# Attention in a fused decoder layer: the order of its units, and value products once per branch

**Trace summary.** The page is one execution under the profiler, slowest core; times in us unless marked ns, Lnnn a source line. Parts: engine busy times, 40 slices in busy tenths (PEclk is TensorE's granted clock), DMA queues, the critical chain, the costliest instruction groups (busy, mean ns, idle before and its releaser), DMA issues.

```text
span 1281.7 us, 14037 instructions
## 1 busy us (share of the span) xinstructions
PE 1206.4 (94%) x4800; PEld 610.1 (48%) x4800; DVE 429.2 (33%) x1375; ACT 270.9 (21%) x618; POOL 137.9 (11%) x122
## 2 busy tenths in 40 slices
PE   7999999998989999999998999999898999999883
PEld 3444555675644444645544444444343444444331
DVE  4210341256634200426652232333222323223216
ACT  2101123336640100502301111111111111111112
POOL 1000000000000000000011221221211222222110
PEclk9999999999999999999999999999998999999997
DMA  9211231630000524240478999999999999999975
GB/s 350 86 66 36 66 105 66 230 131 2 2 1 1 209 96 164 99 159 33 154 267 331 328 384 393 386 389 385 398 387 399 389 397 395 390 401 395 398 257 197
DMA packets 71790, 298.75 MB, mean 233 GB/s; under 512 B 10082, under 2 KB 17378, under 8 KB 47024
## 3 DMA queue, kind: packets, MB, share of 16 engines
q1 hardware_dynamic: 55664, 255.09, 49.9%
q0 software_dynamic: 16064, 42.87, 12.2%
HBM read 280.94 MB, written 32.51 MB: 245 GB/s over the span
## 4 chain that ended last, share of the span: by engine, by line
PE 84%; DVE 5%; DMA 5%; issue 3%; ACT 3%; SPq 0%; DVEq 0%; POOLq 0%; ACTq 0%
PE proj L1238 24%; PE proj L813 13%; PE outp L1246 12%; PE proj L1046 4%; PE proj L1069 4%; PE tran L1222 3%; PE proj L1113 3%; PE proj L916 2%; PE proj L1135 2%; PE proj L926 2%; DMA sum_rows<-ysb,scur 2%; PE tran L783 2%; DMA xg<-x_rows,gidx 2%; PE tran L989 1%; PE outp L1006 1%
## 5 line engine op out<-in xcount | busy, mean ns | idle before, releaser
L1238 PE MATMUL proj<-wgu,xgT 128*64 128x512 f32 (+1 forms) x1024 | 335.8, 603 | 11.7 <-issue 9.0
L1238 PEld LDWEIGHTS proj<-wgu,xgT 128*64 128x64 f32 (+1 forms) x1024 | 130.7, 164 | 184.6 <-issue 182.4
L813 PE MATMUL proj<-ring,xT 128*128 128x512 f32 (+1 forms) x448 | 186.0, 571 | 2.6 <-DMA ring<-in_w_in 1.7
L1246 PE MATMUL outp<-wdown,eactT 128*64 128x512 f32 (+1 forms) x512 | 173.6, 607 | 3.2 <-ACT eactT L1649 1.8
L813 PEld LDWEIGHTS proj<-ring,xT 128*128 128x128 f32 x448 | 84.4, 193 | 90.2 <-issue 84.4
L1246 PEld LDWEIGHTS outp<-wdown,eactT 128*64 128x64 f32 (+1 forms) x512 | 63.2, 165 | 79.3 <-issue 76.6
L2189 DVE TENSOR_TENSOR eact<-egate,proj 128x256 f32<-128x256 f32 x45 | 19.0, 421 | 223.5 <-ACT egate L1643 223.5
L712 POOL DMA_INDIRECT sum_rows<-ysb,scur x46 | 72.9, 1584 | 163.5 <-DVE ysb L2177 84.9
L706 POOL DMA_INDIRECT xg<-x_rows,gidx x47 | 48.8, 1038 | 336.0 <-DVE snext L2085 133.8
L1643 ACT ACTIVATE egate<-proj 128x256 f32<-128x256 f32 x45 | 17.3, 384 | 296.9 <-PE proj L1238 296.9
L2177 DVE TENSOR_SCALAR ysb<-outp,wcur 128x512 f32<-128x512 f32 x46 | 34.5, 751 | 120.4 <-PE outp L1246 120.4
(11 more groups left out here) (327 smaller groups left out, 1195.3 us busy)
## 6 DMA issues: line engine op xcount, KB each, us to landing
wgu<-in_w_gate SPq DMA_DIRECT2D x64, 1024.0 KB, 26.6
wgu<-in_w_up SPq DMA_DIRECT2D x64, 1024.0 KB, 32.6
wdown<-in_w_down SPq DMA_DIRECT2D x64, 1024.0 KB, 31.7
ring<-in_w_in SPq DMA_DIRECT2D x5, 2048.0 KB, 15.6
ring<-in_w_xkv SPq DMA_DIRECT2D x4, 2048.0 KB, 8.1
ring<-in_w_out SPq DMA_DIRECT2D x2, 2048.0 KB, 13.9
ring<-in_w_xq SPq DMA_DIRECT2D x2, 2048.0 KB, 12.6
ring<-in_w_xo SPq DMA_DIRECT2D x2, 2048.0 KB, 8.0
```

The lines of the kernel that those rows point to most:

```text
L813: last = mm(pp[b][:, 0:W_COLS[c]], xT[:, k, t * P:(t + 1) * P], w[:, k, :], start=(k == 0), stop=(k == KD - 1))
L1238: last = mm(hps[rows, :], xgT[:, k, rows], gu[SLOT_OF[i]][:, :, k, :], start=(k == 0), stop=(k == KD - 1))
L1246: last = mm(yps[m][rows, :], eactT[:, k, rows], wdown[SLOT_OF[i]][:, k, m * 512:(m + 1) * 512], start=(k == 0), stop=(k == 1))
```

**Timings so far.**

| | us |
|---|---|
| median of 3 runs | 1284.25 (1283.15 to 1289.12) |
| the profiled execution's own time | 1283.59 |
| its span, first to last instruction | 1281.7 |
| first score product of this stage starts at | 282.3 |
| first output projection after it starts at | 372.1 |
| PE busy in the stretch 283 to 373 | 78.2 |
| DVE busy in it | 54.5 |
| ACT busy in it | 58.3 |
| granted TensorE clock in it | 1.00 |

**Computes.**

```python
m_s = (kpos <= t[:, None, None])[:, :, None]
s_s = jnp.einsum('bqghd,bgqnld->bghqnl', qrb, k_sel).astype(jnp.float32) * scale
p_s = jax.nn.softmax(jnp.where(m_s, s_s, NEG).reshape(...), axis=-1)
o_s = jnp.einsum('bghqnl,bgqnld->bqghd', p_s, v_sel)
...
s_w = jnp.einsum('bqghd,bkgd->bghqk', qrb, k_win).astype(jnp.float32) * scale
p_w = jax.nn.softmax(jnp.where(m_w, s_w, NEG), axis=-1)
o_w = jnp.einsum('bghqk,bkgd->bqghd', p_w, v_win)
o = gb[..., 0:1] * o_c + gb[..., 1:2] * o_s + gb[..., 2:3] * o_w
```

**Patch.** The units are ordered by pair, then branch, then query block, so that q runs 0, 1, 2, 3 through one branch before the other branch begins. The value product is issued once per branch, after the transposes of the first unit of the next branch: for each key block k and each head one matmul over all queries from block k on (512, 384, 256 or 128 columns), and the compressed branch's product over 512 columns at once. The transposed probabilities of a whole branch are kept, in two sets. The set of the odd branches lies in two separate places, so its copies are two instructions. The load of the first layer norm's parameters shares memory with it, and is issued after the last value product.

```diff
-ATT = [(pr, q, br) for pr in range(NH // 2) for q in range(TT) for br in range(2)]
+ATT = [(pr, q, br) for pr in range(NH // 2) for br in range(2) for q in range(TT)]
...
-    PT = [at(f"PT{b}", [P, 2, T], F32, O_E + b * 4 * KB) for b in range(4)]
+    PT_both = at("PT_both", [P, 2, TT, T], F32, O_E)
+    PTs = [[PT_both[:, i] for i in range(2)],
+           [at(f"PT{i}", [P, TT, T], F32, o)[:, :, :] for i, o in enumerate((O_DOWN, O_D + 8 * KB))]]
...
-            pool.wait_ge(score_done, SCORE.no("hid", 1) + 1)
+            pool.wait_ge(outp_done, OUTP.no("nsa", NH // 2 - 1) + 1)
             load_norm(lng, 1)
...
-        def att_pv(n):
-
-            pr, q, br = ATT[n]
-            if n % (2 * TT) == 0:
+        def att_pv(branch):
+
+            pr, br = divmod(branch, 2)
+            if br == 0:
                 take("o", OUTP, outp_free, ("nsa", pr))
-            pe.wait_ge(pt_copied, n + 1)
+            pe.wait_ge(pt_copied, TT * (branch + 1))
             o = op[OUTP.no("nsa", pr) % 2]
-            g, cols = 2 * pr // HPG, slice(q * P, (q + 1) * P)
-            heads = [(2 * pr + i, o[ND * i:ND * i + ND, cols]) for i in range(2)]
+            g = 2 * pr // HPG
+            heads = [(2 * pr + i, i, o[ND * i:ND * i + ND, :]) for i in range(2)]
             if br == 0:
-                for h, dst in heads:
-                    mm(dst, vcmp[:, h % HPG, g, :], pcT[:, g, cols], start=True, stop=False)
-            for k in range(q + 1):
-                for h, dst in heads:
-                    last = mm(dst, vsw[:, br, k, g * ND:(g + 1) * ND], PT[n % 4][:, h % 2, k * P:(k + 1) * P],
-                              start=False, stop=(br == 1 and k == q))
-            last.then_inc(pv_done_at(n)[0], 1)
+                for h, i, dst in heads:
+                    mm(dst, vcmp[:, h % HPG, g, :], pcT[:, g, :], start=True, stop=False)
+            for k in reversed(range(TT)):
+                for h, i, dst in heads:
+                    last = mm(dst[:, k * P:T], vsw[:, br, k, g * ND:(g + 1) * ND], PTs[branch % 2][i][:, k, k * P:T],
+                              start=False, stop=(br == 1 and k == 0))
+            last.then_inc(pv_done_at(branch)[0], 1)
...
-            if n >= LAG + 1:
-                att_pv(n - LAG - 1)
+            if n >= LAG + 1 and (n - LAG) % TT == 0:
+                att_pv((n - LAG) // TT - 1)
...
-                if m >= 4:
-                    act.wait_ge(*pv_done_at(m - 4))
-                nc.scalar.activation(PT[m % 4][:, :, cols], tp2[:, :, cols], ACT.Copy).then_inc(pt_copied, 1)
+                branch, q = divmod(m, TT)
+                if branch >= 2 and q == 0:
+                    act.wait_ge(*pv_done_at(branch - 2))
+                if branch % 2 == 0:
+                    nc.scalar.activation(PT_both[:, :, 0:q + 1, q * P:(q + 1) * P],
+                                         tp2[:, :, cols].rearrange("p b (k t) -> p b k t", k=q + 1), ACT.Copy).then_inc(pt_copied, 1)
+                else:
+                    for i in range(2):
+                        last = nc.scalar.activation(PTs[1][i][:, 0:q + 1, q * P:(q + 1) * P], part(q + 1)(tp[i]), ACT.Copy)
+                    last.then_inc(pt_copied, 1)
```

More of the change, by code:

```diff
@@ L533, in chunk_used, with pv_done_at @@
         return proj_done, PROJ.no(*last) + 1
-    def pv_done_at(n):
-        pr, i = divmod(n, 2 * TT)
-        return (outp_done, OUTP.no("nsa", pr) + 1) if i == 2 * TT - 1 else (pv_done, (2 * TT - 1) * pr + i + 1)
+    def pv_done_at(branch):
+        pr, br = divmod(branch, 2)
+        return (outp_done, OUTP.no("nsa", pr) + 1) if br else (pv_done, pr + 1)
     block = ctx.enter_context(nc.Block())
```

**Forecast.** Took the three-engine chain, not busy TensorE (78 of 90 us), as the bound; 2 us saved, 15 for the chain, 2 for split copies, less 1 to 2 for a smoother start, gave 1300 us, range 1290 to 1309.

**Outcome.** Change in run time: +2.1%.

| | before | after |
|---|---|---|
| median, us | 1284.3 | 1310.92 |
| runs, us | 1283.15 to 1289.12 | 1309.34 to 1317.44 |
| span of the profiled execution, us | 1281.7 | 1308.7 |
| first output projection starts at, us | 372.1 | 392.6 |
| mean granted clock over the span | 0.987 | 0.973 |

The changed kernel takes 1.0211 times as long (95% interval 1.0194 to 1.0229). The output projection, which follows the attention stage, starts 20.5 us later (392.6 - 372.1), so that much of the loss is made by the stage's end, and some 6 us behind it. In the profiled executions the stage's first scores started at 281.3 us after the change and at 282.3 before, so that the stage itself is 21.4 us longer. Positions and durations inside a kernel are read from one profiled execution of each.

A forecast was written before the change was run, and what follows sets the result against it.

The forecast's parts named there:

- a chain through three engines: Attention stage: scores, VectorE maxima, ScalarE exponentials and copy precede the next transposes; 12.6 us per branch, 25.3 per pair against 21.5.
- its four terms: One branch after its four-block scores: 3.4 us to next transposes, 1.7 transposes and scores, 2.9 round trip, 4.7 to next four-block scores.
- fewer, wider matmuls save about 2 us: Value products on TensorE: same columns in fewer instructions, about 6.0 us per pair instead of 6.5, giving back 2 us in all.
- the granted clock stays where it was: Attention stage: durations were taken at the full granted clock seen before the change, with no term for a fall.
- the chain costs 16 us: Attention stage: 15 us over four pairs, plus 2 for split copies, less 1 to 2 for a smoother start.
- the round trips: Attention chain: 25.3 us per pair against 21.5 now, 15 us more over four pairs.
- the split copies of odd branches: Copies of odd branches, now two instructions: about 0.5 us each branch, adding 2 us.
- a smoother start: Attention stage's start: expected to take 1 to 2 us off the added time.
- the rest simply shifts with the stage's end: Everything after the attention stage: bound to the stage's end and shifts with it.
- the late load of the norm's parameters costs nothing: First layer norm's parameters: land in 9 us and are needed 17 us after the stage, so cost nothing.
- VectorE and ScalarE catch up during the block: Rival, attention stage: TensorE then never waits for copies, ending near 1276 us; faster by over 0.5% was given 7%.

**Why the prediction was right in its main mechanism and wrong in its size.**

**The outcome and its main cause.** The change made the kernel 26.6 us slower (1284.3 to 1310.9). The main cause is where it puts the value product: one block of 2.3 to 3.2 us of TensorE ahead of the next four-block scores, on the chain that VectorE and ScalarE wait for, while the turns that had a value product to fill them now have none. The attention stage ended 20.5 us later (its successor starts at 392.6 instead of 372.1). With the same matmuls, copies, buffers and order of units, and the block moved to where TensorE waits for a copy, the stage ended only 1.2 us later than before (373.3), and the kernel took 1291.7 us. The other 6 us are lost behind the stage, and their cause stays open.

**That the change makes the kernel slower, on a chain through three engines: right.** The prediction followed one branch along scores, maxima, exponentials, copy and transposes, and got 12.6 us per branch against 10.7 (its four terms add up to 12.7). At full clock, in a run of the changed kernel with extra matmuls in its waits, it measured 12.4 (six branches in 74.34 us). With the order of the units changed alone it is 11.2, and the lumped block brings the rest; with the new order and the block in the other place it is 10.6.

**That fewer, wider matmuls save about 2 us: right in kind, and worth nothing.** The block took 2.3 us without and about 3.2 us with the compressed branch's part, where 2.6 and 3.4 were reckoned; that is about 5.5 us a pair against 6.5, or 4 us over the four pairs. The kernel got slower all the same, since the block lies on the chain.

**That the granted clock stays where it was: wrong, and the largest term that failed.** The prediction noted a full clock in this stage and took all durations from it, so that a fall of the clock stood at nothing in its sum. In the changed kernel TensorE waits 2.3 to 3.0 us once per branch, and seven times the granted clock fell to half with the end of the wait or up to 1.8 us behind it, for 3.4 us and at the end 6.9 us, in which TensorE had work (at 302.4 to 306.0 it was 0.53, with TensorE busy for 3.55 of 3.60 us). Before, the longest wait for a copy was 1.1 us and there was no fall. The Trainium skill, "TensorE: Matmul & The Clock Gate", section "HAM oscillation — how this bites in real kernels", describes a like pattern, a loop in which bursts of matmuls alternate with waits for DMA and each burst starts throttled, and advises to rearrange the loop so that TensorE is kept busy. The traces agree in the main: seven falls here, four of them a little after the burst's start, and one when the block was moved into the wait. The size: six branches took 80.09 us instead of 74.34, that is 5.75 us, and the end of the last branch ran at half clock too (eight transposes 1.94 us instead of 1.06, the last block 4.13 instead of 2.37), another 2.6 us. So about 8.4 us are the clock's. The stage itself is 21.4 us longer, as it also began 0.9 us earlier, which leaves about 13 us for the chain at full clock.

**That the chain costs 16 us: right in kind, too high.** The sum was 15 us for the round trips, 2 for the split copies of odd branches, less 1 to 2 for a smoother start. At full clock the six branches took 74.34 us against 64.4 before, 3.3 us a pair, where 3.8 and 0.5 for the copies were reckoned. A split copy took 0.66 us where a single one took 0.59, and 1.08 instead of 1.02 for the largest. The smoother start did not come: from the stage's first scores to the second four-block scores it took 16.3 us instead of 14.0. The overpriced chain and the missing clock partly cancelled: 16 us were forecast for the stage, and with the stage's loss alone the kernel would have stayed inside the range of 1290 to 1309.

**That the rest simply shifts with the stage's end: wrong here, and its cause is open.** This is the step that put the time outside the range: some 6 us are lost behind the stage. Up to the down projection of the shared expert, at 671 us, every matmul comes 20.5 us later than before. Its first eight matmuls then fall into a half-clock stretch, which costs 1.5 us. The kernel after, with the same place in the kernel before under it:

```profile
671.49 5.15 PE L1150 MATMUL proj<-ring,sactT 128*128 128x512 f32 x8
```

```profile
651.00 3.68 PE L1148 MATMUL proj<-ring,sactT 128*128 128x512 f32 x8
```

Windows over the expert part, from the first to the last transposes of gathered rows, and two short ones within it, of the kernel after (columns: stretch and its length, busy us of PE, PEld, DVE, ACT and POOL, granted clock, DMA share, GB/s):

```profile
715.80:722.90 7.10, 6.68 (x18) 2.23 (x20) 0.00 (x0) 0.00 (x0) 0.64 (x1) 0.55 1.02 385
...
1241.20:1248.40 7.20, 4.87 (x16) 2.48 (x18) 0.81 (x3) 0.60 (x1) 1.04 (x1) 0.53 0.97 403
```

```profile
689.00:1263.00 574.00, 551.48 (x2118) 252.97 (x2117) 169.11 (x640) 88.44 (x182) 116.93 (x90) 0.98 1.00 381
```

The same of the kernel before:

```profile
667.00:1234.00 567.00, 548.05 (x2116) 251.84 (x2115) 168.65 (x639) 88.32 (x182) 116.97 (x90) 0.99 1.01 384
```

```profile
690.00:693.50 3.50, 3.50 (x5) 1.33 (x5) 0.36 (x3) 0.15 (x1) 0.00 (x0) 0.54 0.57 233
```

After, the part is 7 us longer, and some 2 us of that are won back behind it. TensorE is idle for 22.5 us of it instead of 19.0, and the clock is low for longer: one fall is twice as long (7 us at 716 for 3.5 us at 690), and one near 1241 has no counterpart in this part before. From the output projection to the end, the half-clock stretches add up to 46.0 us after and to 34.2 before. If TensorE had been busy in all of the 11.8 us more, half speed would have cost it 5.9 us, an estimate that comes near the loss. A rival is the stream of weights: the DMA engines are busy throughout in both (shares 1.00 and 1.01, 381 and 384 GB/s), so TensorE's idle time may come from there and the falls of the clock with it. All this was read from one execution of each and is argued, not shown. The kernel before varies in a like way by itself: of 19 executions of it three had a mean granted clock of 0.980 and took 1289.9 to 1290.7 us, and the other sixteen had 0.986 to 0.989 and took 1281.7 to 1287.5. It is not a general effect of starting later: with redundant matmuls that delay the kernel before by 10.4 and by 31.2 us it took 10.8 and 31.4 us more. A delay of 20.8 us, the size of this stage's loss, gave 25.0 us by the medians and 18.8 to 28.9 by the interval of the ratio, so that a part of the 6 us may belong to this very shift. The kernel with the block moved lost 4 to 6 us behind its stage, too. This stays open.

**That the late load of the norm's parameters costs nothing: right.** It was issued at 392.0 us and first read at 408.5 us, and up to 671 us every matmul kept the same shift of 20.5 us.

**The rival, that VectorE and ScalarE catch up during the block: wrong.** They have one unit's scores to work on, and then stand idle: VectorE for 2.91 us and ScalarE for 3.47 us ahead of the next unit, and TensorE waited 22.4 us in all for copies where it had waited 9.0.

**What to carry to other kernels.**

Merging small matmuls whose columns stay the same saved 4 us of TensorE's time here and none of the kernel's, since it took away the filler of a pipeline of several engines. Place a merged block where its engine now waits, not ahead of the work that the other engines wait for: the place alone was worth 19.3 of the 20.5 us here. When a change opens waits on TensorE that were not there, price the work behind them at half clock too, even if the profile before shows full clock.

**What was not expected of the hardware.**

- Waits of 2.3 to 3.0 us, once in about 13 us, went with a fall of the clock each time. Useless matmuls of 1.9 us in that wait kept it at 1.00 for 90 us and made six branches 5.75 us shorter.
- The half clock falls on the work, not on the wait: each stretch began between the end of the wait and 1.8 us later, and in the first six, of 3.4 us each, TensorE was busy nearly throughout.
- From the waits alone the falls could not have been told. In the kernel with the new order alone a fall behind a wait of 1.86 us took one branch from 11.2 to 12.7 us (319.11 to 331.84), while a wait of 1.72 us at 301.4 had none behind it. With the block moved, the clock fell at 290.1 behind waits of 1.1 us, and in the changed kernel waits as long at 287 and 289.6 had no fall behind them.
